# Bringing rows into experts, and wide experts' results out, in 1 KB quarters turned by VectorE's block transpose

## The chip, the cores and the metric

One of the eight cores of a Trainium2 chip runs the kernel. The metric is the device time of one execution in microseconds (us), lower is better.

## What is computed

One transformer layer on 1024 rows of 1024 fp32 values. A mixer (gated MLP and gated delta rule, about the first 700 us) gives `h`. Then each row goes to its best 4 of 32 experts, and what they give is added back with the row's gates:

```python
def expert_block(args):
    xb, e = args
    gu = xb @ w_gu[e] + b_gu[e]
    gate, up = jnp.split(gu, 2, axis=-1)
    gate = jnp.minimum(gate, SWIGLU_LIMIT)
    up = jnp.clip(up, -SWIGLU_LIMIT, SWIGLU_LIMIT)
    return ((up + 1.0) * (gate * jax.nn.sigmoid(SWIGLU_ALPHA * gate))) @ w_down[e] + b_down[e]
...
    h = h + mix @ w_out[l]
    h = h + moe_ffn(rmsnorm(h, norm_ffn_g[l]), router_w[l], router_b[l], ...)
return rmsnorm(h, final_norm_g)
```

## The kernel before

The mixer stage leaves `h` and its normed rows (without the gain) in DRAM, and a list of rows and gates for each expert. The experts then run one after the other, by turns a wide one (132 to 224 rows, 15 of them) and a narrow one (88 to 128 rows, 17 of them). An expert has six weight slots of 2 MB in SBUF: four for the gate and up products (eight groups m = 0 to 7, two to a slot), two for the down product. SyncE's queue refills them in that order as each is used up. GpSimd gathers the next expert's rows with indirect DMAs of 128 rows; TensorE transposes them (eight transposes of 128x128 for each 128 rows) between the gate/up and the down product, and VectorE copies them from PSUM with the gain. VectorE, ScalarE and GpSimd (in this order) make the hidden rows `hT` of each group, which the down product reads. A narrow expert's down product gives rows at once; a wide one's gives columns, which TensorE transposes back during the next expert's groups 3 and 4. GpSimd adds the results to `h` in DRAM with indirect DMAs.

Of the kernel before, what the change touches and what calls it, by code (L numbers as in the profile page):

```python
# [31 lines left out]
TILES = tuple(-(-w // P) for w in ROWS)  # L32
WIDE = sum(n == 2 for n in TILES)
# [14 lines left out]
C_IOTA = C_LV + (LEVELS - 1) * 128  # L48
# [9 lines left out]
def program(nc, x, norm_mix_g, w_in, gm_norm_g, gm_ws, gm_bs, dn_conv_w, dn_a_log, dn_dt_bias,  # L58
# [6 lines left out]
    with ctx:  # L65
# [19 lines left out]
        rank_at = cst[:, C_RANK:C_RANK + NE]  # L85

# [6 lines left out]
        fin_g = sb("fin_g", [P, D])  # L93
# [23 lines left out]
        AW = 47232  # L117
# [33 lines left out]
        bd_raw = r3(cut(256, mix0 + 5760), 2)  # L151
# [45 lines left out]
        wslot = [r3(cut(4096), KT) for _ in range(6)]  # L197
# [4 lines left out]
        xin = r3(cut(2048), 2)  # L202
        xT = r3(cut(2048), KT)
# [9 lines left out]
        hj = xin[:, 1, :]  # L213

# [24 lines left out]
        gu_v = exp_w_gu[0].rearrange("e (k p) (g n) -> e p k g n", p=P, g=2)  # L239
# [14 lines left out]
        def _(sp):  # L254
# [20 lines left out]
            sp.dma_start(bd_raw, exp_b_down[0].rearrange("e (m p) -> (e m) p", p=P).rearrange("(q r) p -> r q p", r=P)).then_inc(p, 16)  # L275
# [13 lines left out]
            sp.dma_start(fin_g[:], final_norm_g.partition_broadcast(P)).then_inc(p, 16)  # L289
# [190 lines left out]
        def _(pe):  # L480
# [5 lines left out]
            def parameters():  # L486
                pe.wait_ge(S("par_in"), 16 * 3)
                for q in range(2):
                    t_.transpose(ps[:, 4, q * P:(q + 1) * P], bd_raw[:, q, :], ident)
# [130 lines left out]
        def _(dve):  # L620
# [11 lines left out]
            def parameters():  # L632
                dve.wait_ge(S("par_T"), 1)
                v.tensor_copy(bd_T[:], ps[:, 4, 0:256])
# [177 lines left out]
        def _(sp):  # L812
# [40 lines left out]
        def _(pool):  # L853
# [41 lines left out]

            def lists(i, s):
# [13 lines left out]
            for i in range(PAIRS):  # L910
                parts_of_L(i)
                if i:
                    for s in range(2):
                        h_root(i - 1, s)
                else:
# [18 lines left out]
            pool.wait_ge(S("first_in"), 16)  # L934
            for j in range(TILES[0]):
# [5 lines left out]
        def _(act):  # L941
# [31 lines left out]
            def h_norm(i, s):  # L973
                act.wait_ge(S("h_rs", s), i + 1)
                a.activation(mixT[s].rearrange("p a b -> p (a b)"), xh[s], ACT.Copy, scale=small[:, 28 + s:29 + s]
                             ).then_inc(S("h2_ready", s), 1)
# [65 lines left out]
            for s in range(2):  # L1042
# [8 lines left out]
                h_norm(PAIRS - 1, s)  # L1051
# [274 lines left out]
        def _(dve):  # L1326
# [22 lines left out]

            def chunk(i):  # L1350
# [152 lines left out]
            rows_of(i, 0)  # L1503
            residual(i, 1, range(1, 2))
# [20 lines left out]
            v.tensor_copy(tab[:, T_MAIN:T_MAIN + NE], bank(7)[:, 0:NE]).then_inc(S("planned"), 1)  # L1525
            dve.wait_ge(S("planned"), 1)

# [27 lines left out]

        TALL = sum(TILES)

        def tiles_to(r):
            return sum(TILES[:r])

# [5 lines left out]


        ffn = ExitStack()
        block = ffn.enter_context(nc.Block(no_gpsimd_drain=True))

# [7 lines left out]
        def _(sp):  # L1578

            def weights(e, b, begun=0):  # L1580
# [8 lines left out]
                for g in range(4, 6):  # L1589
                    sp.wait_ge(S("w_used", g), b + 1)  # L1590
                    sp.dma_start(wslot[g], dn_v[ds(e, 1), :, :, 512 * (g - 4):512 * (g - 3)].rearrange("o p k n -> (o p) k n")
                                 ).then_inc(S("w_in0", g), 16)

            for r in range(NE):
                e = main_expert(sp, r)
                weights(e, r, begun=int(r == 0))
                if TILES[r] == 1:
                    q = narrow_to(r)
                    if q >= 2:
# [11 lines left out]
            sp.wait_ge(S("y_out"), 16 * tiles_to(LAST))  # L1611
# [21 lines left out]
        def _(pool):  # L1633
# [15 lines left out]
            def gather_main(r):  # L1649
                pool.wait_ge(S("idx_in", r % 4), 16 * (r // 4 + (r % 4 > 0)))  # L1650
                gather(idx[r], TILES[r])
# [10 lines left out]
            def gated(b, n, between):  # L1662

                for m in range(8):
                    pool.wait_ge(S("um", m % 2), 4 * b + m // 2 + 1)
# [7 lines left out]

            def scatter_main(r, m):
                if r >= 0 and m == 5 and r + 1 < LAST:
# [24 lines left out]
            pool.wait_ge(S("y_out"), 16 * tiles_to(LAST))  # L1700
# [15 lines left out]
            def last_sums():  # L1716
# [3 lines left out]
                pool.wait_ge(S("y_out"), 16 * TALL)  # L1720
# [6 lines left out]
            with each_more(pool, last_sums, all_again) as i:  # L1727
# [6 lines left out]
                pool.wait_ge(S("y_out"), 32 * i + (16 * TALL + 32))  # L1734
                pool.sem_inc(S("more_stored"), 1)
        @block.scalar
        def _(act):
# [14 lines left out]
            def evict(wide, n, bias):  # L1752
                for d in range(8):
                    act.wait_ge(S("down", d % 2), 4 * wide + d // 2 + 1)
                    if d % 4 == 3:
# [6 lines left out]
            for r in range(NE):  # L1762
# [8 lines left out]
                else:  # L1771
                    for q in range(2):
                        act.wait_ge(S("yt_ps", q), tiles_to(r + 1))
# [20 lines left out]
        def _(pe):  # L1794
# [7 lines left out]
            def rows_in(b, before, wide, tiles):  # L1802

                for j in range(tiles):
                    pe.wait_ge(S("xin", j), 16 * (wide if j else b) + 16)
# [32 lines left out]
            def down_rows(r):  # L1838
                for q in range(2):
                    pe.wait_ge(S("w_in0", 4 + q), 16 * r + 16)  # L1840
                    pe.wait_ge(S("tr_bank", q), tiles_to(r) + 1)
                    for k in range(KT):
                        if q == 0:
                            pe.wait_ge(S("hT"), 8 * r + k + 1)
                        last = t_.matmul(bank(6 + q), hT[:, k, 0:P], wslot[4 + q][:, k, :], start=(k == 0), stop=(k == KT - 1))  # L1845
# [27 lines left out]
            rows_in(0, 0, 0, TILES[0])  # L1873
            for r in range(NE):
                pe.wait_ge(S("xT_sb"), 2 * tiles_to(r + 1))
                gate_up(r, ROWS[r], lambda m: rows_out_main(r - 1, m))
                if r + 1 < NE:
                    rows_in(r + 1, tiles_to(r + 1), wide_to(r + 1), TILES[r + 1])
                if TILES[r] == 2:
                    down(r, ROWS[r], tiles_to(r), wide_to(r))  # L1880
# [4 lines left out]
            with each_more(pe, lambda: None, lambda: pe.sem_inc(S("exp_end"), 1)) as i:  # L1885
                rows_in(i + NE, 2 * i + TALL, i + WIDE, 2)
                pe.wait_ge(S("xT_sb"), 4 * i + (2 * TALL + 4))
                gate_up(i + NE, CAP, lambda m: None)
                down(i + NE, CAP, 2 * i + TALL, i + WIDE)
                pe.wait_ge(S("yv"), 8 * i + (8 * WIDE + 8))  # L1890
                for j in range(2):
                    rows_out(j, i + NE, 2 * i + TALL)

        @block.vector
        def _(dve):
# [77 lines left out]
            def rows_in(before, tiles):  # L1973

                for j in range(tiles):
# [4 lines left out]
                dve.sem_inc(S("xin_free"), 1)  # L1980

            def rows_out(j, before, of):

                for r in range(2):
                    dve.wait_ge(S("yt_ps", r), before + (j + 1))
                    v.tensor_scalar(yt[:, j, 512 * r:512 * (r + 1)], bank(6 + r), of[:, j, 1:2], None, ALU.mult).then_inc(S("tr_bank", r), 1)
# [25 lines left out]
            def rows_out_narrow(r):  # L2012
                to = y_home(r)[:, 0, :]
                if y_before(r):
                    dve.wait_ge(S("y_out"), 16 * tiles_to(y_before(r)))
                b = narrow_to(r)
                dve.wait_ge(S("bd_in", b % 2), 16 * (b // 2 + 1))
                for q in range(2):
                    half = to[:, 512 * q:512 * (q + 1)]
                    dve.wait_ge(S("yt_ps", q), tiles_to(r + 1))  # L2020
# [5 lines left out]
            def rows_out_main(r, m):  # L2026
# [6 lines left out]
                if m == 3:  # L2033
                    if y_before(r):
                        dve.wait_ge(S("y_out"), 16 * tiles_to(y_before(r)))
# [10 lines left out]
            def tile_scale(t, n):  # L2046
                dve.wait_ge(S("f_rs"), 2 * n + t // 4 + 1)
                v.scalar_tensor_tensor(hc[:, t, :], hc[:, t, :], small[:, 32 + t:33 + t], fin_g[:], ALU.mult, ALU.mult  # L2048
                                       ).then_inc(S("out_ready"), 1)

            rows_in(0, TILES[0])
            for r in range(NE):
                biases(main_expert(dve, r), eb[r % 2])
                if r == LAST:
                    rows_out_narrow(r - 1)
                clamps(r, ROWS[r], eb[r % 2], (lambda m: rows_out_main(r - 1, m)) if r < LAST else lambda m: None)
                if r + 1 < NE:
                    rows_in(tiles_to(r + 1), TILES[r + 1])
# [121 lines left out]
```

## Time and profile before

| | |
|---|---|
| time, median of 3 runs (lowest to highest) | 2276.16 us (2275.43 to 2278.61) |
| the profiled execution: own time; span on the page | 2276.2 us; 2276.2 us |
| TensorE matmul busy (PE) | 2180.9 us, 96% |
| TensorE weight loads busy (PEld) | 1797.5 us, 79% |
| VectorE (DVE), ScalarE (ACT), GpSimd (POOL) busy | 749.2, 366.7, 577.7 us |
| chain that ended last, by engine | PE 75%, DVE 3%, issue 3%, POOL 1%, DMA 1% |
| granted TensorE clock, mean | 0.975 of full speed |
| DMA moved | 505.99 MB in 381988 packets, mean 222 GB/s |
| queue of the indirect DMAs | 19136 packets, 43.29 MB |

Matmuls overlap, so the mean length of one is more than its share of TensorE's time; the share is busy time over count. The chain's rows count the time in which the named engine was what everything else waited for.

### The profile page before, as it was taken

How to read it: one execution, taken by the hardware profiler on the slowest of the kernel's cores; microseconds unless marked ns; L12 is line 12 of the kernel's file. 1: busy time of each engine (PE TensorE's matmuls, PEld its weight loads, DVE VectorE, ACT ScalarE, POOL GpSimd, SP SyncE). 2: the span in 40 equal slices, each digit the busy share in tenths (PEclk: the TensorE clock that was granted, in tenths of full speed). 3: DMA queues.
4: the chain of work that ended last, by engine and by line, in shares of the span. 5: the costliest groups of instructions: out<-in, count | busy, mean ns of one | idle time of the engine just before them, and what ended most of it. 6: DMA issues, size and time to landing. Idle time of an engine off the chain costs nothing.

```text
span 2276.2 us, 48350 instructions
## 1 busy us (share of the span) xinstructions
PE 2180.9 (96%) x20312; PEld 1797.5 (79%) x20313; DVE 749.2 (33%) x1810; ACT 366.7 (16%) x864; POOL 577.7 (25%) x828
## 2 busy tenths in 40 slices
PE   8999997998896999999999999999999999999997
PEld 5665445677565989898998989889898898998975
DVE  2234776454632172222222222222222222212224
ACT  2222653223220101010100101001010010110101
POOL 1123222222323122222222222222232222322222
PEclk9999997989997999999999999999999999999999
DMA  8000114011107788888989799998999979899897
GB/s 266 1 0 19 20 36 155 20 48 49 46 21 256 258 276 275 287 262 279 293 273 325 227 343 296 291 320 287 305 303 298 327 239 341 269 348 352 265 327 287
DMA packets 381988, 505.99 MB, mean 222 GB/s; under 512 B 19248, under 2 KB 295284, under 8 KB 381720
## 3 DMA queue, kind: packets, MB, share of 16 engines
q1 hardware_dynamic: 362632, 459.58, 60.3%
q0 software_dynamic: 19136, 43.29, 7.0%
q8 instruction: 162, 2.65, 0.5%
q14 instruction: 58, 0.48, 0.1%
HBM read 472.19 MB, written 33.05 MB: 222 GB/s over the span
## 4 chain that ended last, share of the span: by engine, by line
PE 75%; DVE 3%; issue 3%; POOL 1%; DMA 1%; DVEq 0%; POOLq 0%; ACT 0%; SPq 0%; ACTq 0%
PE ps L1832 40%; PE ps L1860 12%; PE ps L1845 10%; PE ps L1259 5%; PE ps L1810 2%; PE ps L1819 1%; PE ps L1110 1%; DVE arena L1371 1%; PE ps L1061 1%; PE ps L1068 1%; DVE arena L1358 1%; PE ps L1104 0%; POOL arena L1671 0%; PE ps L1217 0%; DVE arena L2048 0%
## 5 line engine op out<-in xcount | busy, mean ns | idle before, releaser
L1832 PEld LDWEIGHTS ps<-arena 128*64 128x64 f32 (+1 forms) x12544 | 962.3, 152 | 19.0 <-issue 16.6
L1832 PE MATMUL ps<-arena 128*64 128x108 f32 (+29 forms) x12544 | 974.8, 273 | 1.3 <-DVE arena L1978 0.8
L2002 DVE TENSOR_SCALAR arena<-ps,arena 128x108 f32<-128x108 f32 (+29 forms) x256 | 92.4, 361 | 1067.2 <-PE ps L1832 1063.5
L1668 POOL TENSOR_TENSOR arena<-arena 128x108 f32<-128x108 f32 (+29 forms) x256 | 133.1, 520 | 1071.6 <-DVEq L2009 1071.6
L1860 PE MATMUL ps<-arena 128*128 128x224 f32 (+14 forms) x1920 | 273.4, 303 | 0.2 <-POOL arena L1671 0.2
L1744 ACT ACTIVATE arena<-arena 128x108 f32<-128x108 f32 (+29 forms) x256 | 81.5, 318 | 1181.2 <-DVE arena L2002 1181.2
L1860 PEld LDWEIGHTS ps<-arena 128*128 128x128 f32 x1920 | 270.4, 189 | 1.0 <-POOL arena L1671 0.4
L1845 PE MATMUL ps<-arena 128*128 128x512 f32 x544 | 236.4, 592 | 0.0
L1845 PEld LDWEIGHTS ps<-arena 128*128 128x128 f32 x544 | 102.0, 190 | 122.1 <-issue 121.4
L550 PE MATMUL ps<-arena 128*128 128x384 f32 (+1 forms) x512 | 171.8, 495 | 2.4 <-DMA arena<-in_w_in 2.4
L550 PEld LDWEIGHTS ps<-arena 128*128 128x128 f32 x512 | 97.6, 193 | 68.6 <-DVE arena L653 2.7
L563 PE MATMUL ps<-arena 128*128 128x512 f32 x336 | 146.3, 593 | 0.8 <-DVE arena L700 0.8
L1671 POOL TENSOR_TENSOR arena<-arena 128x108 f32<-128x108 f32 (+29 forms) x256 | 123.4, 482 | 20.1
L563 PEld LDWEIGHTS ps<-arena 128*128 128x128 f32 x336 | 63.6, 190 | 80.4 <-issue 78.4
L1259 PE MATMUL ps<-arena 128*128 128x512 f32 x256 | 112.9, 595 | 0.8 <-DVE arena L1427 0.8
L247 POOL TENSOR_TENSOR small<-small,cst 128x4 f32<-128x4 f32 (+1 forms) x35 | 28.7, 821 | 328.7 <-DVE small L244 318.2
L1259 PEld LDWEIGHTS ps<-arena 128*128 128x128 f32 x256 | 47.5, 190 | 56.0 <-issue 54.5
L2003 DVE TENSOR_SCALAR arena<-ps,arena 128x108 f32<-128x108 f32 (+29 forms) x256 | 90.1, 352 | 0.2
L1659 POOL DMA_INDIRECT h_dram<-arena x46 | 80.4, 1749 | 30.6 <-issue 15.8
L1759 ACT ACTIVATE arena<-ps,arena 128x224 f32<-128x224 f32 (+14 forms) x120 | 48.0, 400 | 231.3 <-PE ps L1860 231.3
L2006 DVE TENSOR_SCALAR arena<-arena 128x108 f32<-128x108 f32 (+29 forms) x256 | 61.0, 238 | 32.0 <-issue 1.4
L732 DVE SCALAR_TENSOR_TENSOR arena<-arena,vT 128x512 f32<-128x512 f32 x72 | 66.4, 923 | 5.9 <-issue 0.4
(283 smaller groups left out, 1526.1 us busy)
## 6 DMA issues: line engine op xcount, KB each, us to landing
arena<-in_exp_w_gu SPq DMA_DIRECT2D x256, 1024.0 KB, 10.0
arena<-in_exp_w_down SPq DMA_DIRECT2D x64, 2048.0 KB, 11.3
arena<-in_exp_b_down SPq DMA_DIRECT2D x17, 512.0 KB, 10.1
arena<-in_x SPq DMA_DIRECT2D x16, 512.0 KB, 9.0
arena<-in_w_in SPq DMA_DIRECT2D x8, 1024.0 KB, 9.7
h_dram<-arena SPq DMA_DIRECT2D x16, 512.0 KB, 2.9
arena<-in_w_out SPq DMA_DIRECT2D x1, 4096.0 KB, 14.2
arena<-h_dram SPq DMA_DIRECT2D x8, 512.0 KB, 13.5
```

What stands on the lines that cost most here:

```text
L550: last = t_.matmul(bank(bk)[:, to:to + width], yT[:, k, t * P:(t + 1) * P], wuvz[:, k, c0:c0 + width], start=(k == 0), stop=(k == KT - 1))
L563: last = t_.matmul(to, left[:, k, :], right[:, k, :], start=(k == 0), stop=(k == KH - 1))
L1259: last = t_.matmul(bank(4 * s + 1 + n), mixT[s][:, k, :], wout[:, k, 512 * n:512 * (n + 1)], start=(k == 0), stop=(k == KT - 1))
L1659: pool.indirect_dma_start(h_dram, bass.IndirectOffsetOnAxis(ap=rows[0:p, j, 0:1], axis=0), of[0:p, j, :], None, compute_op=ALU.add).then_i ...
L1668: v.tensor_tensor(gmn[m % 2][:, 0:n], gmn[m % 2][:, 0:n], umn[m % 2][:, 0:n], ALU.mult).then_inc(S("gum", m % 2), 1)
L1671: v.tensor_tensor(hT[:, m, 0:n], gmn[m % 2][:, 0:n], sg[m % 2][:, 0:n], ALU.mult).then_inc(S("hT"), 1)
L1744: a.activation(sg[m % 2][:, 0:n], gmn[m % 2][:, 0:n], ACT.Sigmoid, scale=ALPHA).then_inc(S("sg", m % 2), 1)
L1832: last = t_.matmul(bank(m % 4)[c0:c1, q * CAP:q * CAP + n], wslot[g][:, k, 256 * q + c + c0:256 * q + c + c1], xT[:, k, 0:n], start=(k == ...
L1845: last = t_.matmul(bank(6 + q), hT[:, k, 0:P], wslot[4 + q][:, k, :], start=(k == 0), stop=(k == KT - 1))
L1860: last = t_.matmul(bank(6 + d % 2)[:, 0:n], wslot[g][:, k, c:c + P], hT[:, k, 0:n], start=(k == 0), stop=(k == KT - 1))
L2002: v.tensor_scalar(gmn[r][:, 0:n], bank(m % 4)[:, 0:n], of[:, m:m + 1], LIMIT, ALU.add, ALU.min).then_inc(S("gmn", r), 1)
L2003: v.tensor_scalar(umn[r][:, 0:n], bank(m % 4)[:, CAP:CAP + n], of[:, 8 + m:9 + m], LIMIT, ALU.add, ALU.min)
```

## The change

Rows are gathered in chunks of 32: one indirect DMA brings four quarters of each row (1 KB) to four groups of 32 partitions, and one 32x32 block transpose of VectorE turns all chunks of an expert. Column c of a row, which was on partition c % 128, is now on partition c // 8, so the gate/up weights are loaded in that order too, and the gain is put on the rows before they are stored. A wide expert's down product takes every eighth column of its weights as one weight tile; one block transpose turns its results, a multiplication for each chunk puts the gates on, and one accumulating indirect DMA for each chunk adds the quarters to `h`. The lists of quarters are made by a small matmul and three VectorE instructions for each expert. Both down slots are now freed together at a wide expert's last group.

```diff
-        wslot = [r3(cut(4096), KT) for _ in range(6)]
+        wslot = [r3(cut(4096), KT) for _ in range(4)]
+        wdown = r3(cut(8192), KT)
+        wdown_strided = wdown.rearrange("p k (c m) -> p k m c", m=KT)
...
+        spread = [cut(16) for _ in range(4)]
+        quad_at = [cut(8).bitcast(i32) for _ in range(4)]
+        quad_gate = [cut(8) for _ in range(4)]
...
+        xin_rows = xin.rearrange("p j (c k) -> p j k c", k=KT)
+        xin_quads = xin.rearrange("p j (s n) -> p (j s) n", s=4)
+        h2_quads, h_quads = [ap.rearrange("t (q n) -> (t q) n", q=4) for ap in (h2_dram, h_dram)]
+        y_quads = yt.rearrange("p j (s n) -> p (j s) n", s=4)
...
-        gu_v = exp_w_gu[0].rearrange("e (k p) (g n) -> e p k g n", p=P, g=2)
+        gu_v = exp_w_gu[0].rearrange("e (p k) (g n) -> e p k g n", p=P, g=2)
...
                 sp.wait_ge(S("h_out", s), 16 * PAIRS)
-                sp.wait_ge(S("h2_out", s), 16 * PAIRS)
...
+            def h_gain(i, s):
+                pool.wait_ge(S("h2_scaled", s), i + 1)
+                rows = mixT[s].rearrange("p a b -> p (a b)")
+                v.tensor_tensor(rows, rows, gain_row[:], ALU.mult).then_inc(S("h2_ready", s), 1)
...
+            def last_rows_normed(i, s):
+                dve.wait_ge(S("h_rs", s), i + 1)
+                v.scalar_tensor_tensor(mixT[s].rearrange("p a b -> p (a b)"), xh[s], small[:, 28 + s:29 + s], gain_row[:],
+                                       ALU.mult, ALU.mult).then_inc(S("h2_ready", s), 1)
...
+        def prepared(r):
+            return tuple(e for e in ((0, 1, 2) if r == 0 else (r + 2,)) if e < NE)
...
-                    sp.dma_start(wslot[g], dn_v[ds(e, 1), :, :, 512 * (g - 4):512 * (g - 3)].rearrange("o p k n -> (o p) k n")
+                    half = slice(512 * (g - 4), 512 * (g - 3))
+                    sp.dma_start(wdown[:, :, half], dn_v[ds(e, 1), :, :, half].rearrange("o p k n -> (o p) k n")
...
+            def gather_chunk(r, c):
+                pool.indirect_dma_start(xin_quads[:, c, :], None, h2_quads,
+                                        bass.IndirectOffsetOnAxis(ap=quad_at[r % 4][:, c:c + 1], axis=0)).then_inc(S("chunks"), 16)
...
+            def scatter_quads(r, c):
+                pool.indirect_dma_start(h_quads, bass.IndirectOffsetOnAxis(ap=quad_at[r % 4][:, c:c + 1], axis=0),
+                                        y_quads[:, c, :], None, compute_op=ALU.add).then_inc(S("y_out"), 16)
+
...
+                    return
+                if TILES[r] == 1:
+                    if m == 5:
+                        pool.wait_ge(S("y_out"), 16 * outs_to(r))
+                        scatter(idx[r], r, ROWS[r], y_home(r))
+                    return
+                if m == 3:
+                    pool.wait_ge(S("yt"), r + 1)
                     if r:
-                        pool.wait_ge(S("y_out"), 16 * tiles_to(r))
-                    scatter(idx[r], r, ROWS[r], y_home(r))
+                        pool.wait_ge(S("y_out"), 16 * outs_to(r))
+                if 3 <= m < 3 + CHUNKS[r]:
+                    scatter_quads(r, m - 3)
...
+            def gather_ahead(r, m):
+                if r >= NE:
+                    return
+                if m == 0:
+                    pool.wait_ge(S("xin_free"), r)
+                    if r > 1:
+                        pool.wait_ge(S("chunks"), 16 * chunks_to(r))
+                    pool.wait_ge(S("quad_at"), r + 1)
+                for c in ((0, 1) if m == 0 else (m + 1,)):
+                    if c < CHUNKS[r]:
+                        gather_chunk(r, c)
...
             for r in range(NE):
-                if r + 1 < NE:
-                    pool.wait_ge(S("xin_free"), r + 1)
-                    pool.wait_ge(S("xin", 0), 16 * r + 16)
-                    pool.wait_ge(S("xin", 1), 16 * wide_to(r + 1))
-                    gather_main(r + 1)
-                    if r + 3 < NE:
-                        load_main(r + 3)
+                if r + 3 < NE:
+                    load_main(r + 3)
                 if r == LAST:
-                    pool.wait_ge(S("y_out"), 16 * tiles_to(r - 1))
+                    pool.wait_ge(S("y_out"), 16 * outs_to(r - 1))
                     scatter(idx[r - 1], r - 1, ROWS[r - 1], y_home(r - 1))
-                gated(r, ROWS[r], lambda m: scatter_main(r - 1, m))
+                gated(r, ROWS[r], lambda m: scatter_main(r - 1, m), lambda m: gather_ahead(r + 1, m))
+                for m in range(8, 10):
+                    scatter_main(r - 1, m)
...
-                        act.sem_inc(S("w_used", 4 + d // 4), 1)
                     if d == 7:
+                        for h in range(2):
+                            act.sem_inc(S("w_used", 4 + h), 1)
...
...
                             last = t_.transpose(bank(4 * (1 - j) + r)[:, k * P:(k + 1) * P],
-                                                xin[:, j, (4 * r + k) * P:(4 * r + k + 1) * P], ident)
+                                                xin_rows[:, j, 4 * r + k, :], ident)
...
             def down(b, n, before, wide):
+                for h in range(2):
+                    pe.wait_ge(S("w_in0", 4 + h), 16 * b + 16)
                 for d in range(8):
-                    g, c = 4 + d // 4, (d % 4) * P
-                    if d % 4 == 0:
-                        pe.wait_ge(S("w_in0", g), 16 * b + 16)
...
-                        last = t_.matmul(bank(6 + d % 2)[:, 0:n], wslot[g][:, k, c:c + P], hT[:, k, 0:n],
+                        last = t_.matmul(bank(6 + d % 2)[:, 0:n], wdown_strided[:, k, d, :], hT[:, k, 0:n],
...
-            def rows_out_main(r, m):
-                if r < 0 or TILES[r] == 1:
-                    return
-                if m == 3:
-                    pe.wait_ge(S("yv"), 8 * wide_to(r) + 8)
-                    rows_out(0, r, tiles_to(r))
-                if m == 4:
-                    rows_out(1, r, tiles_to(r))
...
+            def spread_lists(r):
+                for e in prepared(r):
+                    pe.wait_ge(S("spread"), e + 1)
+                    n = 8 * TILES[e]
+                    t_.matmul(bank(4)[:, 16 * (e % 4):16 * (e % 4) + n], same_row, spread[e % 4][:, 0:n], start=True, stop=True
+                              ).then_inc(S("spread_ps"), 1)
+
+            def between_main(r, m):
+                if m == 0:
+                    spread_lists(r)
...
+                    pe.wait_ge(S("xT_sb"), 4)
+                else:
+                    pe.wait_ge(S("xT_in"), r)
+                gate_up(r, ROWS[r], lambda m: between_main(r, m))
...
 
             pe.wait_ge(S("more_ready"), 1)
...
-                        v.tensor_tensor(xT[:, 4 * r:4 * r + 4, j * P:(j + 1) * P], heads(bank(4 * (1 - j) + r)),
-                                        over_cols(ffng_T[:, 4 * r:4 * r + 4]), ALU.mult).then_inc(S("xT_sb"), 1)
+                        v.tensor_copy(xT[:, 4 * r:4 * r + 4, j * P:(j + 1) * P], heads(bank(4 * (1 - j) + r))).then_inc(S("xT_sb"), 1)
...
+            def quads_in(r):
+                dve.wait_ge(S("chunks"), 16 * chunks_to(r + 1))
+                v.transpose(xT.rearrange("p k (c n) -> p k c n", n=32)[:, :, 0:CHUNKS[r], :],
+                            xin_quads.rearrange("p c (n k) -> p k c n", k=KT)[:, :, 0:CHUNKS[r], :]).then_inc(S("xT_in"), 1)
+                dve.wait_ge(S("xT_in"), r)
+                dve.sem_inc(S("xin_free"), 1)
...
+            def spread_list(e):
+                if e:
+                    dve.wait_ge(S("idx_in", e % 4), 16 * (e // 4 + (e % 4 > 0)))
+                if TILES[e] == 2:
+                    v.tensor_tensor(by_chunk(spread[e % 4][:, 8:16]), rec[e][:, :, 1:2].broadcast_to([P, 2, 4]),
+                                    by_chunk(own_chunk), ALU.mult)
+                mine = valid[wide_to(e)] if TILES[e] == 2 else own_chunk
+                v.tensor_tensor(by_chunk(spread[e % 4][:, 0:8]), idx[e][:, :, 0:1].broadcast_to([P, 2, 4]), by_chunk(mine), ALU.mult
+                                ).then_inc(S("spread"), 1)
+
+            def quad_rows(e):
+                dve.wait_ge(S("spread_ps"), e + 1)
+                if e >= 4:
+                    dve.wait_ge(S("y_out"), 16 * outs_to(e - 3))
+                got = bank(4)[:, 16 * (e % 4):16 * (e % 4) + 16]
+                if TILES[e] == 2:
+                    v.tensor_copy(quad_gate[e % 4], got[:, 8:16])
+                    v.scalar_tensor_tensor(quad_at[e % 4], got[:, 0:8], 4.0, pad_quad[wide_to(e)], ALU.mult, ALU.add
+                                           ).then_inc(S("quad_at"), 1)
+                else:
+                    v.tensor_scalar(quad_at[e % 4], got[:, 0:8], 4.0, quadrant, ALU.mult, ALU.add).then_inc(S("quad_at"), 1)
...
-                if m == 3:
+                if m == 1:
                     if y_before(r):
-                        dve.wait_ge(S("y_out"), 16 * tiles_to(y_before(r)))
-                    rows_out(0, tiles_to(r), rec[r])
-                if m == 4:
-                    rows_out(1, tiles_to(r), rec[r])
+                        dve.wait_ge(S("y_out"), 16 * outs_to(y_before(r)))
+                    dve.wait_ge(S("yv"), 8 * wide_to(r) + 8)
+                    chunks = CHUNKS[r]
+                    v.transpose(y_quads.rearrange("p c (b m) -> p c m b", m=KT)[:, 0:chunks],
+                                yv.rearrange("p m (c a) -> p c m a", a=QB)[:, 0:chunks])
+                    dve.drain()
+                    for c in range(chunks):
+                        v.tensor_scalar(y_quads[:, c, :], y_quads[:, c, :], quad_gate[r % 4][:, c:c + 1], None, ALU.mult)
                     dve.drain()
                     dve.sem_inc(S("yt"), 1)
...
+            def between_main(r, m):
+                if m == (1 if r == 0 else 4):
+                    for e in prepared(r):
+                        quad_rows(e)
+                if r < LAST:
+                    rows_out_main(r - 1, m)
...
-                    rows_in(tiles_to(r + 1), TILES[r + 1])
+                    quads_in(r + 1)
```

## Rows read from the trace of the kernel before

**Rows 1.** Instruction groups by shape, 800 us to 2260 us: line, engine, count, busy us, mean ns.

```profile
L1810 PE MATMUL ps<-cst,arena 128*128 128x128 f32 x352 | 44.5, 275 | 1.2 <-issue 1.2
...
L1819 PE MATMUL ps<-cst,arena 128*128 128x128 f32 x240 | 32.8, 280 | 0.0
...
L1860 PEld LDWEIGHTS ps<-arena 128*128 128x128 f32 x1792 | 246.4, 189 | 0.9 <-POOL arena L1671 0.4
```

**Rows 2.** Timeline around a wide expert's gate/up end: start us, us, engine, line.

```profile
1561.02 1.69 POOL L1659 DMA_INDIRECT h_dram<-arena  x1 [0.37 <-issue]
...
1566.49 1.04 PE L1810 MATMUL ps<-cst,arena 128*128 128x128 f32 x8
...
1567.36 17.20 PE L1860 MATMUL ps<-arena 128*128 128x156 f32 x128
...
1568.61 0.52 POOL L1671 TENSOR_TENSOR arena<-arena 128x156 f32<-128x156 f32 x1
```

**Rows 3.** Stretches (us): length, each engine's busy time, TensorE's clock, DMA share, GB/s.

```profile
2000.00:2200.00 200.00, 199.75 (x2327) 181.94 (x2327) 51.10 (x149) 17.80 (x54) 51.65 (x88) 1.00 0.99 327
```

More of the change, by code:

```diff
@@ L32 @@
 TILES = tuple(-(-w // P) for w in ROWS)
+CHUNKS = tuple(-(-w // 32) for w in ROWS)
 WIDE = sum(n == 2 for n in TILES)
@@ L47 @@
 C_ID, C_TRI, C_ONE, C_DIAG, C_LV = 0, 128, 256, 384, 512
-C_IOTA = C_LV + (LEVELS - 1) * 128
+C_SEL = C_LV + (LEVELS - 1) * 128
+C_OWN, C_QUAD, C_VALID = C_SEL + 128, C_SEL + 136, C_SEL + 137
+C_IOTA = C_VALID + 16 * WIDE
 C_WIDTH = C_IOTA + NE
@@ L85, in program @@
         rank_at = cst[:, C_RANK:C_RANK + NE]
+        same_row, own_chunk, quadrant = cst[:, C_SEL:C_SEL + P], cst[:, C_OWN:C_OWN + 8], cst[:, C_QUAD:C_QUAD + 1]
+        valid = [cst[:, C_VALID + 16 * n:C_VALID + 16 * n + 8] for n in range(WIDE)]
+        pad_quad = [cst[:, C_VALID + 16 * n + 8:C_VALID + 16 * n + 16] for n in range(WIDE)]
         def level(l):
@@ L92, in program @@
         gx = [sb(f"gx{s}", [P, 8]) for s in range(2)]
-        fin_g = sb("fin_g", [P, D])
+        gain_row = sb("gain_row", [P, D])
         gmg = sb("gmg", [P, W])
@@ L115, in program @@
         tab = sb("tab", [P, NTAB], i32)
-        AW = 47232
+        AW = 46800
         arena = sb("arena", [P, AW])
@@ L487, in parameters @@
                 pe.wait_ge(S("par_in"), 16 * 3)
-                for q in range(2):
-                    t_.transpose(ps[:, 4, q * P:(q + 1) * P], bd_raw[:, q, :], ident)
+                for m in range(KT):
+                    t_.transpose(ps[:, 4, m * NE:(m + 1) * NE], bd_raw.rearrange("e (p m) -> e m p", m=KT)[:, m, :],
+                                 ident[0:NE, 0:NE])
                 for q in range(4):
@@ L914, in _ @@
                         h_root(i - 1, s)
+                    for s in range(2):
+                        h_gain(i - 1, s)
                 else:
@@ L934, in _ @@
             pool.wait_ge(S("first_in"), 16)
+            for s in range(2):
+                pool.wait_ge(S("h2_out", s), 16 * PAIRS)
             for j in range(TILES[0]):
@@ L1050, in _ @@
                 gate_exp(PAIRS - 1, s)
-                h_norm(PAIRS - 1, s)
         @block.tensor
@@ L1503, in _ @@
             rows_of(i, 0)
+            last_rows_normed(i, 0)
             residual(i, 1, range(1, 2))
@@ L1525, in _ @@
             v.tensor_copy(tab[:, T_MAIN:T_MAIN + NE], bank(7)[:, 0:NE]).then_inc(S("planned"), 1)
+            last_rows_normed(i, 1)
             dve.wait_ge(S("planned"), 1)
+            dve.wait_ge(S("h2_ready", 1), PAIRS)
         mixers.close()
@@ L1554, in more_row, with chunks_to @@
             return eng.value_load(tab[0:1, ds(3 * i + (T_MORE + 1), 1)], min_val=0, max_val=LROWS - CAP)
-        TALL = sum(TILES)
-        def tiles_to(r):
-            return sum(TILES[:r])
+        def chunks_to(r):
+            return sum(CHUNKS[1:r])
         def wide_to(r):
@@ L1565, in narrow_to, with outs_to @@
             return r - wide_to(r)
+        def outs_to(r):
+            return sum(c if n == 2 else 1 for c, n in zip(CHUNKS[:r], TILES[:r]))
+        OUTS, NARROW = outs_to(NE), NE - WIDE
         ffn = ExitStack()
         block = ffn.enter_context(nc.Block(no_gpsimd_drain=True))
+        def prepared(r):
+            return tuple(e for e in ((0, 1, 2) if r == 0 else (r + 2,)) if e < NE)
         def y_home(r):
@@ L1598, in _ @@
                     q = narrow_to(r)
+                    if r == 1:
+                        sp.dma_start(gain_row[:], final_norm_g.partition_broadcast(P)).then_inc(S("gain_in"), 16)
                     if q >= 2:
@@ L1660, in scatter, with gated @@
                                             of[0:p, j, :], None, compute_op=ALU.add).then_inc(S("y_out"), 16)
-            def gated(b, n, between):
+            def gated(b, n, between, ahead=lambda m: None):
                 for m in range(8):
+                    ahead(m)
                     pool.wait_ge(S("um", m % 2), 4 * b + m // 2 + 1)
@@ L1800, in _, with rows_in @@
             pe.wait_ge(S("banks_free"), 1)
-            def rows_in(b, before, wide, tiles):
-                for j in range(tiles):
-                    pe.wait_ge(S("xin", j), 16 * (wide if j else b) + 16)
+            def rows_in(b, before):
+                for j in range(2):
+                    pe.wait_ge(S("xin", j), 8 * before + 16)
                     for r in range(2):
@@ L1840, in down_rows @@
                     pe.wait_ge(S("w_in0", 4 + q), 16 * r + 16)
-                    pe.wait_ge(S("tr_bank", q), tiles_to(r) + 1)
+                    pe.wait_ge(S("tr_bank", q), narrow_to(r) + 1)
+                    pe.wait_ge(S("yv"), 8 * wide_to(r))
                     for k in range(KT):
@@ L1844, in down_rows @@
                             pe.wait_ge(S("hT"), 8 * r + k + 1)
-                        last = t_.matmul(bank(6 + q), hT[:, k, 0:P], wslot[4 + q][:, k, :], start=(k == 0), stop=(k == KT - 1))
+                        last = t_.matmul(bank(6 + q), hT[:, k, 0:P], wdown[:, k, 512 * q:512 * (q + 1)],
+                                         start=(k == 0), stop=(k == KT - 1))
                     last.then_inc(S("yt_ps", q), 1)
             def down(b, n, before, wide):
+                for h in range(2):
+                    pe.wait_ge(S("w_in0", 4 + h), 16 * b + 16)
                 for d in range(8):
-                    g, c = 4 + d // 4, (d % 4) * P
-                    if d % 4 == 0:
-                        pe.wait_ge(S("w_in0", g), 16 * b + 16)
                     if d < 2:
@@ L1885, in _ @@
             with each_more(pe, lambda: None, lambda: pe.sem_inc(S("exp_end"), 1)) as i:
-                rows_in(i + NE, 2 * i + TALL, i + WIDE, 2)
-                pe.wait_ge(S("xT_sb"), 4 * i + (2 * TALL + 4))
+                rows_in(i + NE, 2 * i + 2)
+                pe.wait_ge(S("xT_sb"), 4 * i + 8)
                 gate_up(i + NE, CAP, lambda m: None)
-                down(i + NE, CAP, 2 * i + TALL, i + WIDE)
+                down(i + NE, CAP, 2 * i + NARROW, i + WIDE)
                 pe.wait_ge(S("yv"), 8 * i + (8 * WIDE + 8))
                 for j in range(2):
-                    rows_out(j, i + NE, 2 * i + TALL)
+                    rows_out(j, i + NE, 2 * i + NARROW)
         @block.vector
@@ L1971, in plan_more, with rows_in @@
                 dve.sem_inc(S("more_ready"), 1)
-            def rows_in(before, tiles):
-                for j in range(tiles):
+            def rows_in(before):
+                for j in range(2):
                     for r in range(2):
                         dve.wait_ge(S("xT_ps", r), before + (j + 1))
-                        v.tensor_tensor(xT[:, 4 * r:4 * r + 4, j * P:(j + 1) * P], heads(bank(4 * (1 - j) + r)),
-                                        over_cols(ffng_T[:, 4 * r:4 * r + 4]), ALU.mult).then_inc(S("xT_sb"), 1)
+                        v.tensor_copy(xT[:, 4 * r:4 * r + 4, j * P:(j + 1) * P], heads(bank(4 * (1 - j) + r))).then_inc(S("xT_sb"), 1)
@@ L1980, in rows_in, with by_chunk @@
                 dve.sem_inc(S("xin_free"), 1)
+            def quads_in(r):
[4 more added lines that the diff above has]
+                dve.sem_inc(S("xin_free"), 1)
+            def by_chunk(ap):
+                return ap.rearrange("p (j c) -> p j c", j=2)
@@ L1985, in rows_out @@
                     dve.wait_ge(S("yt_ps", r), before + (j + 1))
-                    v.tensor_scalar(yt[:, j, 512 * r:512 * (r + 1)], bank(6 + r), of[:, j, 1:2], None, ALU.mult).then_inc(S("tr_bank", r), 1)
+                    v.tensor_scalar(yt[:, j, :].rearrange("p (c m) -> p m c", m=KT)[:, 4 * r:4 * r + 4],
+                                    heads(bank(6 + r)), of[:, j, 1:2], None, ALU.mult
+                                    ).then_inc(S("tr_bank", r), 1)
             def biases(e, to):
@@ L2047, in tile_scale @@
                 dve.wait_ge(S("f_rs"), 2 * n + t // 4 + 1)
-                v.scalar_tensor_tensor(hc[:, t, :], hc[:, t, :], small[:, 32 + t:33 + t], fin_g[:], ALU.mult, ALU.mult
+                v.scalar_tensor_tensor(hc[:, t, :], hc[:, t, :], small[:, 32 + t:33 + t], gain_row[:], ALU.mult, ALU.mult
                                        ).then_inc(S("out_ready"), 1)
-            rows_in(0, TILES[0])
+            def between_main(r, m):
[4 more added lines that the diff above has]
+                    rows_out_main(r - 1, m)
+            rows_in(0)
             for r in range(NE):
                 biases(main_expert(dve, r), eb[r % 2])
+                for e in prepared(r):
+                    spread_list(e)
                 if r == LAST:
                     rows_out_narrow(r - 1)
-                clamps(r, ROWS[r], eb[r % 2], (lambda m: rows_out_main(r - 1, m)) if r < LAST else lambda m: None)
+                clamps(r, ROWS[r], eb[r % 2], lambda m: between_main(r, m))
                 if r + 1 < NE:
-                    rows_in(tiles_to(r + 1), TILES[r + 1])
+                    quads_in(r + 1)
                 if r == 1:
@@ L2113, in _ @@
                 dve.wait_ge(S("hT"), 8 * i + (8 * NE + 8))
-                dve.wait_ge(S("y_out"), 32 * i + 16 * TALL)
+                dve.wait_ge(S("y_out"), 32 * i + 16 * OUTS)
                 for j in range(2):
-                    rows_out(j, 2 * i + TALL, rec[0])
+                    rows_out(j, 2 * i + NARROW, rec[0])
                 dve.drain()
@@ L2145, in _constants @@
     c[:, C_BLK:C_BLK + NMORE] = np.arange(NMORE)
+    c[:, C_SEL:C_SEL + P] = row % 32 == col % 32
+    c[:, C_OWN:C_OWN + 8] = row // 32 == col[:, 0:8] % 4
+    c[:, C_QUAD] = i // 32
+    place = 32 * col[:, 0:8] + row % 32
+    for n, w in enumerate(w for w in ROWS if w > P):
+        c[:, C_VALID + 16 * n:C_VALID + 16 * n + 8] = (row // 32 == col[:, 0:8] % 4) & (P * (col[:, 0:8] // 4) + row < w)
+        c[:, C_VALID + 16 * n + 8:C_VALID + 16 * n + 16] = row // 32 + 4 * (SEQ + place) * (place >= w)
     c[:, C_HALF], c[:, C_EPS], c[:, C_PART] = -0.5, EPS, i
```

46 lines of the change are left out of this document (20 added, 26 removed).

## The prediction

> TensorE bounds the expert stage: it is busy for 199.75 of 200 us late in it [rows 3], and the chain of waits runs through it. The change takes its transposes away. On the way in these cost 44.5 / 352 = 0.126 us each, on the way out 32.8 / 240 = 0.137 us [rows 1]: 360 x 0.126 + 240 x 0.137 = 78 us.
>
> Not all of that comes back. After a wide expert's gate/up product the eight transposes from 1566.49 us hid the making of the last hidden group, which was ready at 1568.61 + 0.52 = 1569.13 us; the down product needs it after seven matmuls of 17.20 / 128 = 0.134 us, so it already waited, and without the transposes it waits 1.04 us longer [rows 2]. That is 15 us lost. The 32 small matmuls that spread the lists cost about 4 us. GpSimd gets some 100 more gathers and 55 more scatters, each scatter like the 1.69 us one [rows 2]; during narrow experts they queue between its products, and hidden groups come later: I estimate 1 us for 15 narrow experts, 15 us. Storing the last normed rows later costs about 3 us. VectorE's block transposes should be off the path.
>
> The weight loads of the wide down product now read every eighth value. A load takes 246.4 / 1792 = 0.138 us of its engine's time [rows 1], about the matmul's own pace, so any slowing shows; I put 5 us on the 1920 of them in the sum, with much doubt.
>
> Sum: 78 - 15 - 4 - 15 - 3 - 5 = 36 us saved, so 2240 us.
>
> The strongest way to the other side: strided weight loads run half as fast again, 0.138 to 0.207 us, which costs 1920 x 0.069 = 132 us against the 41 us gained otherwise, and the kernel ends near 2367 us. A weaker one: DMA is at a share of 0.99 [rows 3], and about 30,000 packets of 1 KB, with both down slots freed only at the end of a wide expert, leave weights late; that would eat 20 to 40 us, ending near 2270 us.
>
> I predict 2240 us, between 2208 and 2290 us. Chances: faster 0.72, the same 0.05, slower 0.23.

## The result

The change made the kernel slower by 7%.

| | before | after |
|---|---|---|
| time, median (lowest to highest), us | 2276.56 (2275.43 to 2278.61) | 2439.91 (2432.65 to 2441.24) |
| ratio, 95% interval | | 1.0711, 1.0697 to 1.0726 |
| span of the profiled execution, us | 2276.2 | 2439.5 |
| PE, PEld, DVE, ACT, POOL busy, us | 2180.9, 1797.5, 749.2, 366.7, 577.7 | 2319.2, 1942.4, 810.4, 364.6, 780.5 |
| queue of the indirect DMAs | 19136 packets, 43.29 MB | 28368 packets, 39.67 MB |

### The profile page after: what moved, and what is told of

Read it like the earlier page. It is cut to its first block, busy times and chain, and to the rows that moved or that the text cites. A ratio compares the mean times of both kernels' runs of the same rounds, so it can differ in the third digit from the quotient of the medians.

```text
span 2439.5 us, 47528 instructions
## 1 busy us (share of the span) xinstructions
PE 2319.2 (95%) x19782; PEld 1942.4 (80%) x19783; DVE 810.4 (33%) x1887; ACT 364.6 (15%) x862; POOL 780.5 (32%) x989
## 3 DMA queue, kind: packets, MB, share of 16 engines
q0 software_dynamic: 28368, 39.67, 7.1%
## 4 chain that ended last, share of the span: by engine, by line
PE 76%; DVE 4%; issue 2%; POOL 1%; DMA 1%; DVEq 1%; POOLq 0%; SPq 0%; ACTq 0%
PE ps L1895 38%; PE ps L1924 19%; PE ps L1909 9%; PE ps L1282 5%; PE ps L1133 1%; DVE arena L1399 1%; PE ps L1084 1%; PE ps L1091 1%; DVE arena L1386 1%; DMA arena<-h_dram,arena 1%; PE ps L1127 0%; PE ps L1240 0%; DVE arena L2152 0%; PE ps L1932 0%; PE ps L1195 0%
## 5 line engine op out<-in xcount | busy, mean ns | idle before, releaser
L1924 PE MATMUL ps<-arena 128*128 128x224 f32 (+14 forms) x1920 | 463.1, 403 | 0.0
L1709 POOL TENSOR_TENSOR arena<-arena 128x108 f32<-128x108 f32 (+29 forms) x256 | 143.9, 562 | 994.2 <-DVEq L2109 993.7
L1924 PEld LDWEIGHTS ps<-arena 128*128 128x128 f32 x1920 | 461.8, 337 | 0.0
L1909 PEld LDWEIGHTS ps<-arena 128*128 128x128 f32 x544 | 101.9, 190 | 125.9 <-issue 120.6
L1690 POOL DMA_INDIRECT arena<-h_dram,arena x145 | 144.2, 995 | 55.1 <-DVE arena L2075 22.2
L566 PEld LDWEIGHTS ps<-arena 128*128 128x128 f32 x512 | 98.1, 194 | 68.8 <-issue 3.8
L1716 POOL DMA_INDIRECT h_dram<-arena x85 | 134.8, 1586 | 16.5 <-issue 15.7
L1712 POOL TENSOR_TENSOR arena<-arena 128x108 f32<-128x108 f32 (+29 forms) x256 | 123.5, 482 | 20.1
L579 PEld LDWEIGHTS ps<-arena 128*128 128x128 f32 x336 | 63.6, 190 | 80.4 <-issue 78.4
L1282 PEld LDWEIGHTS ps<-arena 128*128 128x128 f32 x256 | 47.5, 190 | 56.1 <-issue 54.5
L2050 DVE STREAM_TRANSPOSE arena<-arena 128x1024 f32<-128x1024 f32 (+4 forms) x31 | 73.1, 2358 | 12.1 <-DMA arena<-h_dram,arena 6.9
```

Source lines behind the costliest of these rows:

```text
L566: last = t_.matmul(bank(bk)[:, to:to + width], yT[:, k, t * P:(t + 1) * P], wuvz[:, k, c0:c0 + width], start=(k == 0), stop=(k == KT - 1))
L579: last = t_.matmul(to, left[:, k, :], right[:, k, :], start=(k == 0), stop=(k == KH - 1))
L1282: last = t_.matmul(bank(4 * s + 1 + n), mixT[s][:, k, :], wout[:, k, 512 * n:512 * (n + 1)], start=(k == 0), stop=(k == KT - 1))
L1690: pool.indirect_dma_start(xin_quads[:, c, :], None, h2_quads, bass.IndirectOffsetOnAxis(ap=quad_at[r % 4][:, c:c + 1], axis=0)).then_inc(S ...
L1709: v.tensor_tensor(gmn[m % 2][:, 0:n], gmn[m % 2][:, 0:n], umn[m % 2][:, 0:n], ALU.mult).then_inc(S("gum", m % 2), 1)
L1712: v.tensor_tensor(hT[:, m, 0:n], gmn[m % 2][:, 0:n], sg[m % 2][:, 0:n], ALU.mult).then_inc(S("hT"), 1)
```

## The profile after

The groups by shape of the kernel after, 900 us to 2430 us: line, engine, count, busy us, mean ns of one. The first line answers to the third of [rows 1]; the transposes of the other two are gone from this stage, and the other two lines here are what VectorE does instead, on the way in and on the way out.

```profile
L1924 PEld LDWEIGHTS ps<-arena 128*128 128x128 f32 x1792 | 431.0, 337 | 0.0
...
L2050 DVE STREAM_TRANSPOSE arena<-arena 128x1024 f32<-128x1024 f32 x16 | 32.7, 2044 | 3.1 <-issue 3.1
...
L2138 DVE STREAM_TRANSPOSE arena<-arena 128x1280 f32<-128x1280 f32 x8 | 20.3, 2539 | 2.4 <-issue 2.4
```

One weight load of the wide down product rose from 189 to 337 ns, and loads, which overlap, now take 431.0 / 1792 = 0.241 us of the engine's time in place of 0.138 us. The page's lines for that product:

```profile
L1924 PE MATMUL ps<-arena 128*128 128x224 f32 (+14 forms) x1920 | 463.1, 403 | 0.0
...
L1924 PEld LDWEIGHTS ps<-arena 128*128 128x128 f32 x1920 | 461.8, 337 | 0.0
```

Before, the matmuls took 273.4 us and the loads 270.4 us. That both are nearly equal says little, as it held before too. What tells is how a product's time goes with the rows of its expert. Before, it grew with them (the widest and the narrowest of the wide experts, 700 us to 2276 us):

```profile
L1860 PE MATMUL ps<-arena 128*128 128x224 f32 x128 | 24.4, 351 | 0.0
L1860 PE MATMUL ps<-arena 128*128 128x132 f32 x128 | 14.8, 275 | 0.0
```

After, it is the same for both (700 us to 2440 us):

```profile
L1924 PE MATMUL ps<-arena 128*128 128x132 f32 x128 | 30.9, 403 | 0.0
...
L1924 PE MATMUL ps<-arena 128*128 128x224 f32 x128 | 30.9, 403 | 0.0
```

So before, the rows that move through TensorE set the pace (0.19 and 0.12 us for each matmul), and after, something that does not depend on them: the loading of the weights.

The timeline after, around the end of a wide expert's gate/up product (the same expert as [rows 2]: 156 rows).

```profile
1653.56 0.52 POOL L1712 TENSOR_TENSOR arena<-arena 128x156 f32<-128x156 f32 x1
1655.66 30.79 PEld L1924 LDWEIGHTS ps<-arena 128*128 128x128 f32 x128
1655.79 30.88 PE L1924 MATMUL ps<-arena 128*128 128x156 f32 x128
...
1657.91 0.52 POOL L1712 TENSOR_TENSOR arena<-arena 128x156 f32<-128x156 f32 x1
```

The down product takes 30.88 us where it took 17.20 us. The last hidden group is ready at 1657.91 + 0.52 = 1658.43 us, 2.6 us after the product began. The matmuls of its first seven steps now last 14 x 0.241 = 3.4 us (each step is two matmuls: 128 for 8 groups of 8 steps), so the wait that I had forecast there is not seen: slow loads cover it. (At the old pace seven steps took 14 x 0.134 = 1.9 us.)

The same late stretch as [rows 3] in the kernel after:

```profile
2000.00:2200.00 200.00, 200.00 (x1814) 183.94 (x1812) 51.44 (x136) 15.71 (x48) 71.09 (x98) 1.00 0.86 278
2168.00:2199.00 31.00, 31.00 (x134) 30.87 (x134) 3.38 (x7) 2.94 (x8) 3.77 (x5) 1.00 0.41 122
```

TensorE is still never idle and its granted clock is full (1.00), so neither a wait nor the clock explains the loss: the instructions themselves are slower. The second line is one wide down product; DMA is at 0.41 there, as both down slots are freed only at its end (the run with the strided tile in the kernel before, below, has the slots freed one by one and 0.56). In the whole stretch DMA has room (0.86 against 0.99).

What TensorE waited for after, 800 us to 870 us (us in total, times, longest):

```profile
PE ps L1932 <- DVE arena L2065: 21.0, 1, 21.0
PE ps L1895 <- issue: 1.4, 2, 1.2
PE ps L1909 <- POOL arena L1712: 1.1, 1, 1.1
```

L1932 is the small matmul that spreads an expert's list, L2065 the VectorE instruction that prepares it. VectorE's timeline says why it was late, once, at the third expert:

```profile
830.25 3.42 DVE L2050 STREAM_TRANSPOSE arena<-arena 128x1792 f32<-128x1792 f32 x1 [3.01 <-DMA arena<-h_dram,arena]
833.82 1.23 DVE L1978 TENSOR_TENSOR arena<-arena 128x1024 f32<-128x1024 f32 x1
...
864.12 0.15 DVE L2036 CAST tab<-arena 128x1 int32<-128x1 f32 x1
...
865.57 0.16 DVE L2065 TENSOR_TENSOR arena<-arena,cst 128x8 f32<-128x8 int32 x1
```

L1978 to L2036 is the planning of further blocks, 30 us of VectorE once in a run. It stands ahead of the third expert's list in program order. Before, TensorE needed nothing from VectorE at that point but free banks.

The wait costs more than its 21.0 us. TensorE's granted clock fell to half while it stood idle, and was still there when the matmuls went on at 865.79 us:

```profile
866.00:871.00 5.00, 5.00 (x16) 4.96 (x17) 0.68 (x3) 0.37 (x1) 2.20 (x3) 0.50 0.09 26
872.00:882.00 10.00, 10.00 (x60) 10.00 (x59) 2.07 (x6) 0.75 (x2) 2.82 (x4) 1.00 0.57 172
```

At 0.50 of full speed (1.2 GHz) 16 matmuls took 5 us; at 1.00 (2.4 GHz) 60 took 10 us, so 16 would take 2.7 us. The low clock cost about 2.3 us behind the wait, an estimate from these two rows.

The whole difference, by phase of TensorE: the time from the first matmul of each product to that of the next one, as the timelines give it, added up (us).

| phase | before | after | difference |
|---|---|---|---|
| until the first gate/up matmul | 713.3 | 719.1 | +5.8 |
| 15 wide gate/up products and what follows them | 555.6 | 570.1 | +14.5: +23.4 at the third expert, -8.9 at the others |
| 15 wide down products | 272.6 | 462.0 | +189.4 |
| 17 narrow gate/up products and what follows them | 486.4 | 437.0 | -49.4 |
| 17 narrow down products | 234.0 | 237.0 | +3.0 |
| from the end of the last one | 14.3 | 14.3 | 0.0 |
| sum | 2276.2 | 2439.5 | +163.3 |

So taking the transposes out brought 58 us, small matmuls for the lists included, and the down products took 189 us. Where nothing else changed, from the middle of the stage on, a wide gate/up phase fell by 0.65 us and a narrow one by 3.7 us. The first narrow experts fell by less, one of them by 0.9 us. There TensorE was idle for 5.3 us in five places, 0.3 us before; the profile names nothing that it waited for, and the cause is open.

## The experiments

**Neighbouring weights.** The kernel after with one line changed.

```diff
-                        last = t_.matmul(bank(6 + d % 2)[:, 0:n], wdown_strided[:, k, d, :], hT[:, k, 0:n],
+                        last = t_.matmul(bank(6 + d % 2)[:, 0:n], wdown[:, k, P * d:P * (d + 1)], hT[:, k, 0:n],
```

> The kernel after, with one thing undone: a wide expert's down product reads 128 neighbouring weights as one tile instead of every eighth of 1024. Its results then sit in the wrong output columns; counts, transfers, slots and waits are those of the kernel after. Theory (the strided weight loads set the pace of the down product, 15 x 30.8 us = 462 us against 273 us in the trace before): it goes back to a pace that grows with the expert's rows, and the kernel takes 2440 - 189 = 2251 us, up to 2265 us if the missing transposes now expose the wait for the last hidden group, as I had forecast. Rival (the later freeing of the two down slots and the 1 KB gathers and scatters hold TensorE up): it stays above 2400 us.

Measured: 2277.49 us (2271.09 to 2280.64), ratio to before 1.0003, 0.9992 to 1.0014. That is 162 us less than the kernel after: the strided loads are the cause of nearly all the loss, and the rival as it was put (above 2400 us) falls. But it is 12 to 26 us more than I expected: with the loads repaired the change brings nothing. The page's lines of the down product, span 2274.0 us:

```profile
L1924 PE MATMUL ps<-arena 128*128 128x224 f32 (+14 forms) x1920 | 277.6, 305 | 11.3 <-POOL arena L1712 9.1
L1924 PEld LDWEIGHTS ps<-arena 128*128 128x128 f32 x1920 | 272.2, 190 | 15.1 <-POOL arena L1712 12.6
```

And all of TensorE's waits of over 1 us in the expert stage:

```profile
PE ps L1932 <- DVE arena L2065: 20.6, 1, 20.6
PE ps L1924 <- POOL arena L1712: 9.1, 14, 0.9
PE ps L1895 <- issue: 5.7, 7, 1.5
PE ps L1895 <- DMA arena<-in_exp_w_gu: 4.2, 4, 1.6
PE ps L1873 <- DMA arena<-h_dram,arena: 2.8, 1, 2.8
PE ps L1924 <- issue: 2.3, 1, 2.3
PE ps L1909 <- DMA arena<-in_exp_w_down: 1.1, 1, 1.1
```

The second line is the wait for the last hidden group (L1712 makes it): 0.65 us at each of 14 wide experts, which the transposes used to cover. The wide down products took 285.6 us against 272.6 us before. The fourth and the last line are new as well: weights come late. The third line was 0.3 us before and 5.3 us in the kernel after; what is behind it is open. The sixth is one wait ahead of a wide down product, late in the stage, where weights came late too at the product before it; the profile does not name what ended it. The list's wait of 20.6 us is as in the kernel after.

One more loss stands behind the last down product. Both kernels' SyncE queues issue the final loads of `h` (the last line of each) behind the last weights. Before:

```profile
2186.06 33.01 SPq L797 DMA_DIRECT2D arena<-in_exp_w_gu  x8
...
2233.52 6.04 SPq L1605 DMA_DIRECT2D arena<-h_dram  x8
```

With neighbouring weights:

```profile
2188.71 33.16 SPq L813 DMA_DIRECT2D arena<-in_exp_w_gu  x8
...
2232.15 5.86 SPq L1645 DMA_DIRECT2D arena<-h_dram  x8
```

TensorE's last matmul ended 10.0 us earlier than before (2251.96 against 2261.93 us), but the queue was only 1.4 us earlier, and the time from the end of the last product to the end of the kernel rose from 14.3 to 22.0 us. The chain that ended last says why. Before, it went through GpSimd's last gather, behind the last hidden group:

```profile
2251.29 1.81 POOL arena L1702
```

With neighbouring weights GpSimd issues that gather at 2240.58 us, and the chain goes through the landing of the loads of `h` at 2249.50 us instead:

```profile
2234.66 14.84 DMA arena<-h_dram
```

Late in the kernel the transfers set the end, not TensorE. By the same phases as above: start +3.0, wide gate/up +22.4 at the third expert and -7.1 at the others, wide down +13.0, narrow gate/up -44.7, narrow down +3.4, end +7.7; sum -2.3 us, and the spans differ by -2.2 us.

**The list ahead of the planning, on top of it.**

```diff
-                for e in prepared(r):
+                for e in (prepared(r) if r != 2 else ()):
                     spread_list(e)
...
                 if r == 1:
+                    for e in prepared(2):
+                        spread_list(e)
                     plan_more()
```

> The kernel with neighbouring weights, and VectorE makes the list that the third expert's small matmul waits for before the long planning of further blocks, not behind it. Results as in the run with neighbouring weights. Theory (TensorE's one wait of 21 us at that matmul comes only from VectorE's order of work): 20 to 23 us less than with neighbouring weights alone, near 2229 us. Rival (the wait would then end at the late gather of that expert's rows, or move to the first hidden groups of that expert): under 10 us less.

Measured: 2260.85 us (2257.74 to 2262.01), ratio to before 0.9927, 0.9905 to 0.9949: 16.6 us less than with neighbouring weights alone, between the two expectations. The wait of 20.6 us is gone, and the third expert's gate/up phase fell from 67.4 to 50.8 us (45.0 us before). What is left is in part a new wait, of the kind that the rival named, for a bank that VectorE frees after the planning:

```profile
PE ps L1895 <- DMA arena<-in_exp_w_gu: 7.0, 5, 2.6
...
PE ps L1895 <- DVEq L2104: 4.7, 1, 4.7
```

TensorE's clock was at half for 3 us behind that wait as well. Waits for gate/up weights rose from 4.2 to 7.0 us in the same run: what TensorE gains is in part given to the transfers.

**Every second value.** The kernel after, another weight tile.

```diff
-                        last = t_.matmul(bank(6 + d % 2)[:, 0:n], wdown_strided[:, k, d, :], hT[:, k, 0:n],
+                        last = t_.matmul(bank(6 + d % 2)[:, 0:n], wdown.rearrange("p k (b c m) -> p k b m c", c=P, m=2)[:, k, d // 2, d % 2, :], hT[:, k, 0:n],
```

> The kernel after, with every second value of 256 as a weight tile in place of every eighth of 1024 (results in wrong columns). Theory A (each load of a value that lies in a 16-byte line of its own is slow, and two values to a line are enough): the pace of neighbouring weights, near 2251 us. Theory B (the load's time grows with the stride): between, its matmuls at some 0.15 to 0.2 us each, 2290 to 2370 us. Theory C (any stride is as slow as eight): 2440 us.

Measured: 2278.28 us in one execution, as with neighbouring weights. Theories B and C fall.

```profile
L1924 PE MATMUL ps<-arena 128*128 128x224 f32 (+14 forms) x1920 | 277.1, 304 | 11.0 <-POOL arena L1712 9.0
L1924 PEld LDWEIGHTS ps<-arena 128*128 128x128 f32 x1920 | 271.9, 195 | 14.7 <-POOL arena L1712 12.5
```

**The strided tile alone, in the kernel before.**

```diff
-                        last = t_.matmul(bank(6 + d % 2)[:, 0:n], wslot[g][:, k, c:c + P], hT[:, k, 0:n],
+                        a, m = divmod(4 * k + d % 4, 8)
+                        tile = wslot[g].rearrange("p k n -> p (k n)").rearrange("p (a c m) -> p a m c", a=4, m=8)[:, a, m, :]
+                        last = t_.matmul(bank(6 + d % 2)[:, 0:n], tile, hT[:, k, 0:n],
```

> The kernel before, with one thing of the change put in: in a wide expert's down product the weight tile is every eighth of 1024 neighbouring values of the same slot (the values of its rows are mixed, so wide experts' results are wrong); transposes, gathers, scatters and the freeing of slots stay as before. Theory (the strided loads alone): 15 down products of 30.8 us in place of 273 us in all, 2276 + 189 = 2465 us. Rival (it takes the change's transfers or its later freeing of slots as well): under 2350 us.

Measured: 2463.23 us in one execution, 187 us over before. The down products took 462.5 us, as in the kernel after (462.0), and the gate/up and narrow phases stayed within 1.5 us of before. Nothing else of the change is needed for the loss. The page's lines, and below them one wide down product (136 rows) by the same view as above:

```profile
L1862 PE MATMUL ps<-arena 128*128 128x224 f32 (+14 forms) x1920 | 463.6, 403 | 0.0
L1862 PEld LDWEIGHTS ps<-arena 128*128 128x128 f32 x1920 | 461.8, 337 | 0.0
```

```profile
2182.40:2213.30 30.90, 30.90 (x132) 30.77 (x130) 2.28 (x7) 2.94 (x8) 3.71 (x5) 1.00 0.56 185
```

**Every fourth value.** As with every second, with `m=4` and `[:, k, d // 4, d % 4, :]`.

> The kernel after, with every fourth value of 512 as a weight tile in place of every eighth of 1024 (results in wrong columns). With every second value the kernel has just taken 2278 us, as with neighbouring ones (2277 us), its load 195 ns against 190 ns; with every eighth a load takes 337 ns. Theory A (a load slows once each value lies in a 16-byte line of its own): as slow as every eighth, 337 ns, TensorE's pace 0.241 us for each matmul, 2440 us. Theory B (time grows with the distance): a load at some 240 ns and 2310 to 2370 us. Theory C (only distances of over 16 bytes are slow): 2277 us.

Measured: 2430.61 us in one execution. A value in each 16 bytes is nearly as slow as one in each 32; theories B and C fall, and A holds up to 3%.

```profile
L1924 PE MATMUL ps<-arena 128*128 128x224 f32 (+14 forms) x1920 | 450.7, 397 | 0.0
L1924 PEld LDWEIGHTS ps<-arena 128*128 128x128 f32 x1920 | 449.3, 329 | 0.1
```

## Why the prediction was wrong

I forecast 2240 us, between 2208 and 2290 us; it took 2440 us. Below, "with neighbouring weights" means the changed kernel with one thing undone: a wide expert's down product loads 128 adjacent values as one weight tile and not every eighth of 1024. It took 2277 us.

- **The failed step: "I put 5 us" on the strided weight loads of the wide down product.** They cost 189 us, and this is the main cause of the outcome. A load went from 189 to 337 ns and from 0.138 to 0.241 us of TensorE's time, the same for 132 rows as for 224, as it no longer hides behind matmuls that take 0.12 to 0.19 us each. With that tile alone put into the old kernel it took 2463 us in place of 2276; with the tile alone taken out of the new one, 2277 in place of 2440. I had this as the strongest way to the other side, at half as slow again and 132 us; the true factor is 0.241 / 0.138 = 1.75. The rows before could not price it, as every weight load in them reads neighbouring values. The 0.138 us that I read as a load's time was the pace that the moving rows set: with 132 rows a load and its matmul took 14.8 / 128 = 0.116 us in the kernel before. So there was little slack, and the price ran from 6.5 us for the expert of 224 rows to 16.1 us for that of 132. An unpriced slowdown of 1920 instructions with so little slack, with a possible price above the whole gain, should have had more than a small share of the sum, and the range had to reach it.
- **The transposes, 78 us.** The mechanism was right, the size somewhat too high. Narrow gate/up phases fell by 49 us and wide ones, the third expert apart, by 9 us, small matmuls included. From the first of each row of transposes to the matmul behind it, the trace before gives 72 us for all 600: eight are busy for 1.04 us, but the next product begins 0.87 us after they do (at 1567.36 and 1566.49 us). What lies between these 72 us and the 58 us gained is the small matmuls and some 6 us lost in the first narrow experts, whose cause is open.
- **The small matmuls for the lists, 4 us.** Too low: from their own start to that of the next matmul they took 7.6 us. And one of them became a wait of 21 us, with TensorE's clock at half for 5 us behind it: VectorE prepares the third expert's list behind 30 us of planning. In the kernel with neighbouring weights, moving it ahead took the time from 2277.5 to 2260.9 us. I had read where VectorE's work lay by its load (33%) and not by its order. TensorE had until then been coupled to VectorE with four banks of slack, and the new matmul comes right behind the first group.
- **The uncovered wait for the last hidden group, 15 us.** This is what the down product waits for once no transposes stand ahead of it. In the kernel as changed it is not there, as slow loads cover it. With neighbouring weights it is: 9.1 us of waits shown at 14 wide experts, and 13.0 us in the wide down phases. My arithmetic took a step for one matmul when it is two, so it had the wait already there before, where TensorE was idle for 0.2 us in all; that the 1 us for each expert came out about right is luck.
- **GpSimd's gathers and scatters delaying narrow experts, 15 us.** Refuted. Its busy time rose by 203 us, but in the new kernel TensorE waited for a narrow expert's hidden group once, 1.1 us; with neighbouring weights it was once as well, 1.0 us.
- **The late storing of the last rows, 3 us.** Probably too low. The first gate/up matmul began at 713.3 us in the old kernel and at 710.3 us in the old kernel with the strided tile; in the five profiled kernels with the change it began at 716.3 to 721.6 us, 3 to 11 us later and 7 us in the mean. As this start differs by 3 to 5 us among kernels that are alike up to there, the size stays rough, and which part of the change delays it was not tried.
- **Weights late, 20 to 40 us, as the weaker rival.** Off in the kernel as changed, where longer down products leave DMA at 0.86. With neighbouring weights it holds in part: 5.3 us of waits for weights, and 7.7 us at the end, since the last loads of `h` were issued only 1.4 us earlier while TensorE was done 10 us earlier. Which part of the change makes the transfers late (packets of 1 KB, or slots freed later) was not taken apart; that they come near the end of their room was there before, at a share of 0.99.

So the gain that was meant, 58 us, is real where TensorE alone is looked at. Even with the loads repaired, where it was 52 us, it went to the 22 us at the third expert, to the 13 us of the uncovered wait, to the transfers, and to small losses at the start and in the narrow down products. With the list moved ahead, 15 us remained.

With every second value as the weight tile a load took 195 ns and the kernel 2278 us, and with every fourth 329 ns and 2431 us. The Trainium skill, SBUF — State Buffer, section "Door 1: The DMA port swizzle", says that SBUF is read in lines of 16 bytes, and that at least two accesses to a line are needed for the full rate. These two runs agree with it; they show the step, and that the lines are its reason is the page's account. The same note says that 4 fp32 values may be strided over for free; here one value in four was as slow as one in eight to 3%, so the measurement decides against that sentence.

## What to carry to other kernels

A strided weight tile is not free on TensorE: use at least two fp32 values of every 16 bytes, as every second value cost nothing here, or put the order into the transfer that fills the slot (not tried here), and time the one instruction by itself when no row of the trace has its access pattern. Before an engine gets a new wait on another one, read that engine's program order at the one irregular place (planning, set-up), not its average load. Transposes that stand between two products may cover a latency, so taking them out gives less than they last, and where DMA is at 0.99 the rest is soon taken by the transfers.

## What the runs showed of the hardware

- A weight load of 128 fp32 values from each partition took 190 ns for neighbouring values, 195 ns for every second, 329 ns for every fourth and 337 ns for every eighth; of TensorE's time the last two took 0.23 and 0.24 us, for 132 to 224 moving rows alike. It is a step between 8 and 16 bytes of distance, not a slope.
- VectorE's block transposes with one side at a distance of 32 bytes took 2.0 ns a value (1024 in 2044 ns, 1280 in 2539 ns), while a comparison of 1024 pairs of values took 1.23 us. Whether the distance or the transpose makes it so was not tried; it was off TensorE's path.
- An indirect gather of 128 quarters of 1 KB occupied GpSimd for 0.99 us, as did one of 128 rows of 4 KB before (993 ns): at these two sizes its cost there goes by the number of pieces, not by their bytes.
- While TensorE was idle for 21.0 us its granted clock fell from 1.00 to 0.50, and it stayed there for the first 5 us of work behind the wait: 16 matmuls in 5 us, against 60 in 10 us at 1.00.
